# Eight PSUM banks and one order for five engines: another order of the items, and HGRN's state products made for two chunks at once in two banks

## The chip, the cores and the metric

One Trainium2 chip (trn2), all 8 of its cores. Every core runs the same program on its own part of the batch: one of the 8 prompts, and 16 of the 128 sample sequences. The time is device microseconds of the slowest core. Lower is better.

## The reference

One inference step of a trunk of two layers, d_model 1024, for a prompt group (8 sequences of 2048 tokens) and a sample group (128 sequences of 4 tokens that bring a state of their own).

```python
# layer 0: h = rmsnorm(x);  p = h @ w_in   -> u (S5), q, k, v, g (retention)
#   S5: 32 groups of 16 channels, each with a 64-wide complex diagonal state
#       s[t] = a * s[t-1] + B u[t];  y = gelu(Re(C s) + D u);  y * sigmoid(y @ glu_w + glu_b)
#   retention: 4 heads of 128, q and k turned by the rotary of their position, decay gamma_h,
#       in chunks of 128:  o = (q k^T * decay) v + q_dec (q @ S);  S = gamma^c S + k_dec^T v
#   x += concat(s5, rmsnorm(o) * silu(g)) @ w_out
# layer 1: h = rmsnorm(x);  p = h @ w_in   -> q, f, v, g
#   HGRN2: 8 heads, state 128x128, forget gate with a lower bound
#       o = (q k^T * mask) v + q @ S;  S = ef * S + k^T v;  rmsnorm(o) * silu(g)
#   x += o @ w_out
# behind each: x += (silu(conv3(h @ w_gate)) * (h @ w_up)) @ w_down     (d_ff 2816)
# final rmsnorm
```

The outputs are y of both groups and the last states of S5, of retention, of HGRN and of the convolution.

## The kernel before, in words

**Segments and stages.** The prompt is worked through in 4 segments of 512 tokens, s = 0 to 3. Segment 1 (SMP) also carries the core's 64 sample tokens: it is 576 columns wide and its products are made in two spans of 288. Layer 0's mixer is called "ab" (S5 and retention), layer 1's "c" (HGRN). `MIXERS` (L221) is the order of the eight mixer stages: ab0, ab1, c0, c1, ab2, ab3, c2, c3. From the second on, the MLP of another segment or layer is worked in between (`MLPS`, L222): during ab1 the MLP of segment 0's layer 0, during c1 that of segment 0's layer 1, and so on; the last MLP is the tail. Products run on TensorE in bf16 with the channels on the partitions and tokens as columns; weights come in 512 KB tiles on GpSimd's DMA queue, the small loads and the reordering of S5's results through DRAM go by SyncE's.

**One order for all engines.** `program_order` (L318) builds one list, ORDER, and each of the five engines goes down it and issues its share of every item. Within a mixer the items and their weights come from `ab_main` (L229) or from `c_main` and `c_step` (L268, L282); `merged` (L303) puts the pieces of the MLP between them in proportion to the weights. An MLP's pieces (`mlp_points`, L292) are G f (gate product of tile f of 22, then ScalarE's linear part of the convolution and VectorE's taps), U f (up product, ScalarE's silu, VectorE's product of both), and D half mo (down product of eight output tiles, for each half of the 22, and VectorE's addition to x). Each G, U or D piece of 512 columns is some 8 to 11 TensorE products.

**Items of ab.** xsq and xss: squares on ScalarE (L1948) and their sums on TensorE (L588); h: the normed input; u, qk, col0 and vg: input projections; rope and sincos: the angle on VectorE (`rope_dve`, L1155 to 1168, range reduction at 1124 to 1128, 1133 to 1135) from positions that `rope_sp` (L1145) loads, sine and cosine on ScalarE (L1140, 1142). For retention tile t of 128 tokens: sc (scores, and the transposed keys "ktr", L1531, L1536; mask and keys scaled on VectorE, L1547, 1551), o (L1568, 1569), kv (L1604; state's update on VectorE, L1614), yt (sum of squares and root on ScalarE, L1581, 1593, 1595; scaling on VectorE, L1630, 1636), ytr (transposes, L1648; copy, L1657). For S5 step t: sv (product with B, L1246; VectorE's rotation L1259, 1272 and the scan L1291; GpSimd's rotation back in `s5_out_pool`, L1306 to 1313, issued in the same item) and sy (L1328, 1336; skip L1350, GELU L1363). In ab0 alone the tables for S5 are made: ye (VectorE, L1024, two halves), tab (TensorE L1087, ScalarE L1096). "wait" is the place where the samples' work would be and weighs 16; "last" stores S5's last states; `unshuffle_sp` (L1206) brings y back from DRAM behind sy 1 and sy 3; glu (L1791, gates L1808, products L1823); then the eight "out" products (L1834), their addition to x and squares (L1844, L1850), and oss, the sum.

In segment 1 come the samples' items: s5s, s5y, and ru 0 to 15, one retention state each (`rets_unit_pe`, L1700: rq reads the state with the queries, L1711, and rkv makes the new one, L1715), in c1 the hu items (`hgs_unit_pe`, L2595).

**Items of c.** For each of two groups g of four heads (`c_own`, L261) F, V, G, Q, T: the projections (L2309, L2321) and transposes (L2425). Then eight chunks of 64 tokens. For chunk ch: kv (k^T v, L2463 to 2472, four products that contract over 64 rows, the lower or upper half of the array by the parity of the chunk; VectorE updates the state, L2484), o (L2499, 2506, for a pair of chunks together, at its even one what of the state stands), cast (ScalarE's bf16 copy of the state, L2515, which the next chunk's state update and o wait for). For each pair p: sc (scores, L2448; mask on VectorE, L2458) and ss (the sums of the squares, L2531; ScalarE's logarithm and exponential, L2541, 2543; VectorE's scaling L2549, and GpSimd's product L2559). The step of one chunk is

```python
p = [(("kv", g, ch), 4)]                                              # L284
if ch % 2 == 0 and ch > 0:
    p += [(("ss", g, ch // 2 - 1), 1)]
if ch % 2 == 1 and ch + 1 < HC:
    p += [(("sc", g, ch // 2 + 1), 1)]
return p + first + [(("o", g, ch), 2), (("cast", g, ch), 3)] + second
```

**Banks.** PSUM has eight banks of 128 x 512 fp32. Banks 0 to 2 turn over among the MLP's products; P0, P1, X, Y, Z (3 to 7) are the mixer's. `point_products` (L395) gives each product its bank; the bank table follows from it and ORDER (`bank_table`, L482). Before a product TensorE waits (`taken`, L502) for the signals that say that the bank's last use has been read; `TAKEN` (L381) names them:

```python
"ktr": ("r_kd",), "akv": ("r_state",), "sc": ("h_scm",), "ss": ("h_rs",), "kv": ("h_st",),
```

So behind an ss a bank comes free with ScalarE's exponential (h_rs), behind a sc with VectorE's mask (h_scm), behind a kv with the update of the state (h_st). Before, in c: sc and ss take X, kv Y, o Z or P1; in ab: v P0, g P1, asc Y, ktr and akv X, ao Z.

**Places in SBUF.** The mixers' buffers lie in one arena and share words by hand-made offsets; the rotary's scratch rr and rtmp lies where later q and k are (L2235).

## Time and profile before

| | before |
|---|---|
| median of 3 timed runs | 2376.21 us (2375.98 to 2376.40) |
| the profiled execution: its time | 2367.2 us |
| its span | 2365.7 us, core 6 (the cores 2347.2 to 2365.7) |
| granted TensorE clock, mean of a core | 0.900 to 0.908 |
| TensorE busy | 1827.3 us, 77% |
| VectorE, ScalarE, GpSimd busy | 56%, 42%, 20% |
| DMA | 283.83 MB, mean 120 GB/s |

How to read it: the profiled execution is one run of the program, and the rows are of its slowest core; its time is what the timed runs measure, for this one execution, and the span is what lies between its first and last instruction. A row of the timeline is start, duration, engine, line, operation, output and inputs, a count when several alike are taken together, and in brackets how long the engine had idled and what ended that. PE is TensorE (PEld its weight loads), DVE VectorE, ACT ScalarE, POOL GpSimd, SP SyncE; L588 is line 588 of the kernel before. The eight stages lie, in the trace, at 0 to 257 us (ab0), to 565 (ab1), to 835 (c0), to 1205 (c1), to 1490 (ab2), to 1742 (ab3), to 1985 (c2), to 2228 (c3), and the tail to 2366.

### The profile page before, as it was taken

What the parts mean: (1) busy time and instruction counts of PE and PEld (TensorE: products, weight loads), DVE (VectorE), ACT (ScalarE), POOL (GpSimd) and SP (SyncE); (2) the same over time, 40 slices, a digit from 0 to 9 for tenths busy, and PEclk for the clock granted to TensorE, in tenths of its full rate; (3) what the DMA queues carried; (4) which work ended last, traced back from release to release, by engine and by line L of the source; (5) the groups of instructions that cost most, each with busy time, mean ns of one, the idle gap of its engine ahead of it and who ended that gap; (6) DMA issues with size and microseconds to landing.
All of it is one profiled execution on the core that took longest, in us unless ns stands there. A gap on an engine that the chain in (4) does not pass through costs nothing.

```text
span 2365.7 us, 34951 instructions; the slowest of 8 cores (2347.2 to 2365.7 us)
## 1 busy us (share of the span) xinstructions
PE 1827.3 (77%) x10438; PEld 926.4 (39%) x10596; DVE 1332.5 (56%) x3180; ACT 985.6 (42%) x1890; POOL 471.9 (20%) x709
## 2 busy tenths in 40 slices
PE   5431888579898878777887866876698889888997
PEld 1220444225555644332254544333343334333343
DVE  7861555445545544455576573755556574556554
ACT  3331443225565653413355454432453455454422
POOL 2130012121212112233310220112112221222110
PEclk9755889799899989988999998998999999999999
DMA  7236535777565655577778646956576767675585
GB/s 147 62 50 145 92 68 91 150 164 133 101 112 97 106 101 90 88 162 170 169 151 204 110 80 134 185 102 115 107 130 103 129 104 125 107 129 99 121 147 120
DMA packets 161318, 283.83 MB, mean 120 GB/s; under 512 B 44000, under 2 KB 99424, under 8 KB 159584
## 3 DMA queue, kind: packets, MB, share of 16 engines
q0 software_dynamic: 59328, 211.84, 54.1%
q1 hardware_dynamic: 101808, 69.74, 10.3%
q8 instruction: 92, 1.51, 0.3%
q14 instruction: 90, 0.74, 0.1%
HBM read 461.04 MB, written 31.72 MB: 208 GB/s over the span
## 4 chain that ended last, share of the span: by engine, by line
PE 44%; DVE 20%; ACT 14%; issue 12%; DMA 8%; SPq 1%; DVEq 1%; POOL 0%; ACTq 0%; POOLq 0%; another core or an unknown queue 0%
PE ps L636 13%; PE ps L649 10%; PE ps L2309 6%; PE ps L1834 4%; PE ps L2321 2%; ACT arena L693 2%; DMA arena<-wgu 2%; DVE arena L735 2%; PE ps L1888 1%; DVE arena L783 1%; PE ps L1506 1%; DMA arena<-pos 1%; ACT L699 1%; DVE arena L1259 1%; DMA y_scr<-arena 1%
## 5 line engine op out<-in xcount | busy, mean ns | idle before, releaser
L636 PE MATMUL ps<-arena 128*128 128x512 bf16 (+1 forms) x3454 | 716.0, 357 | 91.0 <-DVE arena L735 46.2
L636 PEld LDWEIGHTS ps<-arena 128*128 128x128 bf16 x3520 | 341.2, 101 | 388.1 <-issue 151.9
L649 PE MATMUL ps<-arena 128*128 128x512 bf16 (+1 forms) x1732 | 339.6, 350 | 29.8 <-DVE arena L735 12.2
L693 ACT ACTIVATE arena<-ps,consts_sb 128x512 f32<-128x512 f32 (+1 forms) x220 | 156.6, 712 | 446.9 <-PE ps L636 327.0
L2309 PE MATMUL ps<-arena 128*128 128x512 bf16 (+1 forms) x943 | 207.0, 370 | 77.8 <-ACT arena L2757 33.3
L649 PEld LDWEIGHTS ps<-arena 128*128 128x128 bf16 x1760 | 170.9, 100 | 173.8 <-issue 46.3
L735 DVE TENSOR_TENSOR arena<-arena,ps 128x512 bf16<-128x512 f32 (+1 forms) x220 | 126.9, 589 | 162.2 <-ACT arena L699 125.1
L783 DVE SCALAR_TENSOR_TENSOR arena<-ps,consts_sb,arena 128x511 f32<-128x511 f32 x132 | 98.7, 748 | 195.2 <-ACT arena L693 195.0
L559 POOL DMA_DIRECT2D arena<-wgu x176 | 97.0, 552 | 555.9 <-PE ps L636 363.6
L746 DVE TENSOR_TENSOR x<-x,ps 128x512 f32<-128x512 f32 (+1 forms) x160 | 93.7, 592 | 156.3 <-PE ps L649 153.1
L2309 PEld LDWEIGHTS ps<-arena 128*128 128x128 bf16 x960 | 97.0, 104 | 175.6 <-issue 109.1
L1888 PE MATMUL ps<-arena 128*128 128x512 bf16 (+1 forms) x471 | 107.1, 379 | 32.5 <-DVE arena L2036 24.3
L699 ACT ACTIVATE arena<-arena 128x512 f32<-128x512 f32 (+1 forms) x176 | 112.8, 641 | 21.3 <-DVE arena L773 15.4
L1834 PE MATMUL ps<-arena 128*128 128x512 bf16 (+1 forms) x631 | 117.0, 345 | 4.6 <-ACT arena L598 4.1
L559 POOL DMA_DIRECT2D arena<-wd x96 | 52.8, 550 | 297.9 <-PE ps L636 214.9
L2484 DVE SCALAR_TENSOR_TENSOR Shg<-Shg,arena,ps 128x128 f32<-128x128 f32 x256 | 71.6, 342 | 58.8 <-PE ps L2472 53.5
L791 DVE SCALAR_TENSOR_TENSOR arena<-ps,consts_sb,arena 128x510 f32<-128x510 f32 x132 | 98.7, 747 | 5.0 <-DVE arena L783 0.5
L706 ACT ACTIVATE arena<-x 128x512 bf16<-128x512 f32 (+1 forms) x80 | 44.0, 554 | 136.9 <-DVE x L746 136.7
L588 PE MATMUL ps<-arena,mean 128*128 128x512 bf16 (+1 forms) x197 | 46.2, 360 | 63.4 <-ACT arena L1948 56.4
L606 DVE SCALAR_TENSOR_TENSOR arena<-x,consts_sb,arena 128x512 bf16<-128x512 f32 (+1 forms) x144 | 84.8, 642 | 16.8 <-ACT arena L598 16.8
L1834 PEld LDWEIGHTS ps<-arena 128*128 128x128 bf16 x640 | 62.6, 99 | 58.1 <-issue 9.0
L1888 PEld LDWEIGHTS ps<-arena 128*128 128x128 bf16 x480 | 48.5, 105 | 87.8 <-issue 58.5
(252 smaller groups left out, 2554.2 us busy)
## 6 DMA issues: line engine op xcount, KB each, us to landing
arena<-wgu POOLq DMA_DIRECT2D x176, 512.0 KB, 6.6
arena<-wd POOLq DMA_DIRECT2D x80, 512.0 KB, 6.7
arena<-wc POOLq DMA_DIRECT2D x64, 512.0 KB, 6.6
arena<-wab POOLq DMA_DIRECT2D x40, 512.0 KB, 7.9
...
```

Of the source, the lines that this page charges most:

```text
L559: K.nc.gpsimd.dma_start(out=K.f_ring[n % F_RING][:, 0:words], in_=src).then_inc(K.D["f_in%d" % (n % F_RING)](s, l, kind, i), 16)
L636: ins = mm(bank(K, use)[:, 0:n], lhsT=w[:, 0 if kind == "G" else 1, k, :], rhs=F.hF[:, k, c0:c0 + n], start=k == 0, stop=k == KT - 1)
L649: ins = mm(bank(K, use)[:, 0:n], lhsT=w, rhs=F.actT[:, j, c0:c0 + n], start=j == 0, stop=j == FH - 1)
L693: nc.scalar.activation(out=cb[:, c0:c0 + n], in_=b[:, 0:n], func=AF.Identity, bias=K.consts[:, cbo + f:cbo + f + 1], scale=K.consts[:, cw2 ...
L699: nc.scalar.activation(out=cb[:, 0:width(s)], in_=cb[:, 0:width(s)], func=AF.Silu).then_inc(S["f_silu"](s, l, f), 1)
L735: v.tensor_tensor(out=F.actT[:, f % FH, c0:c0 + n], in0=F.cb[f % 2][:, c0:c0 + n], in1=bank(K, ("fu", s, l, f, ci))[:, 0:n], op=ALU.mult). ...
L746: v.tensor_tensor(out=xv, in0=xv, in1=bank(K, ("fd", s, l, half, mo, ci))[:, 0:n], op=ALU.add).then_inc(S["f_x"](s, l, half, mo, ci), 1)
L783: v.scalar_tensor_tensor(out=cb[:, 1:SEGT], in0=b[:, 0:SEGT - 1], scalar=w1, in1=cb[:, 1:SEGT], op0=M, op1=A).then_inc(S["f_tap"]("one", s ...
L791: v.scalar_tensor_tensor(out=cb[:, 2:SEGT], in0=b[:, 0:SEGT - 2], scalar=w0, in1=cb[:, 2:SEGT], op0=M, op1=A).then_inc(S["f_conv"](*(("two ...
L1834: ins = K.nc.tensor.matmul(bank(K, use)[:, 0:n], lhsT=w[:, mo % 2, k, :], rhs=K.L.yT[:, k, c0:c0 + n], start=k == 0, stop=k == KT - 1)
L1888: ins = K.nc.tensor.matmul(bank(K, use)[:, 0:n], lhsT=w[:, j % 2, k, :], rhs=L.hT[:, k, c0:c0 + n], start=k == 0, stop=k == KT - 1)
L2309: ins = K.nc.tensor.matmul(bank(K, use)[:, 0:n], lhsT=w[:, i % 2, k, :], rhs=L.hT[:, k, c0:c0 + n], start=k == 0, stop=k == KT - 1)
```

## The change

Nine edits. (1) ab0's order is written out by hand (`ab_first`): both ye and tab ahead of the first S5 step, the S5 steps in a row, retention's tiles 2 and 3 behind the last sy. (2) rope and sincos of segments 1 and 3 move from the place behind "wait" to the end of the previous segment's main part, behind glu; ScalarE's gates lose their wait for the cosine; the positions are loaded at "last" of ab0 and at sy 3 of ab2, before the second unshuffle; rr and rtmp of segments 1 and 3 go to the arena's first words, VectorE's rope waits for the GELUs, and h 0 for the cosine. (3) ktr takes P0 instead of X. (4) In ab1 to ab3 yt comes before sv. (5) GpSimd's rotation back is an item of its own, sb, behind sv. (6) s5s weighs 14 instead of 4. (7) In c a step begins with ss, the kv products of two chunks are made at the even chunk, alternating between the row halves, into banks Y and X, and sc closes the odd step. (8) In segment 1's MLPs ScalarE's work on the gate of tile f + 1 is issued behind the silu of tile f (`gate_act`, with the body that `mlp_act` had). (9) The samples' state reads of two units are issued together at the even unit, once both states are loaded (in `rets_unit_pe` as shown, in `hgs_unit_pe` alike).

```diff
@@ ab_main
-    p += [(("col0",), 0 if s == 0 else 4), (("vg", 0), 2), (("sc", 0), 3)]
+    if s == 0:
+        return p + [(x, 1) for x in ab_first()]
+    p += [(("col0",), 4), (("vg", 0), 2), (("sc", 0), 3)]
...
-        if t >= 2 and s > 0:
+        if t >= 2:
             p += [(("sy", t - 2), 5)]
-        if t == NT - 1 and s == 0:
-            p += [(("tab",), 0)]
-        p += [(("sv", t), 6), (("yt", t), 2)]
-        if t < 2 and s == 0:
-            p += [(("ye", t), 0)]
-    if s == 0:
-        p += [(("ytr", NT - 1), 1), (("sy", 0), 5), (("sy", 1), 5)]
-    p += [(("sy", 2), 5)] + ([(("ytr", NT - 1), 1)] if s > 0 else []) + [(("last",), 0), (("sy", 3), 5)]
+        p += [(("yt", t), 2), (("sv", t), 5), (("sb", t), 1)]
+    p += [(("sy", 2), 5), (("ytr", NT - 1), 1), (("last",), 0), (("sy", 3), 5)]
...
-        p += [(("s5s",), 4)] + ru[0:3] + [(("s5y",), 4)] + ru[3:] + [(("rend",), 8), (("ytr", NT), 4)]
+        p += [(("s5s",), 14)] + ru[0:3] + [(("s5y",), 4)] + ru[3:] + [(("rend",), 8), (("ytr", NT), 4)]
...
+def ab_first():
+
+    def step(t):
+        return [("sv", t), ("sb", t)]
+
+    p = [("col0",), ("vg", 0), ("sc", 0), ("ye", 0), ("ye", 1), ("tab",), ("vg", 1), ("o", 0), ("kv", 0), ("sc", 1), ("yt", 0)]
+    p += step(0) + [("ytr", 0), ("vg", 2)] + step(1) + [("o", 1), ("kv", 1)] + step(2) + [("yt", 1), ("vg", 3)] + step(3) + [("sc", 2)]
+    p += [("sy", 0), ("sy", 1), ("ytr", 1), ("sy", 2), ("last",), ("sy", 3), ("o", 2), ("kv", 2), ("sc", 3), ("yt", 2), ("ytr", 2)]
+    return p + [("o", 3), ("kv", 3), ("yt", 3), ("ytr", 3), ("wait",), ("glu", 0)]
@@ c_step
-    p = [(("kv", g, ch), 4)]
-    if ch % 2 == 0 and ch > 0:
-        p += [(("ss", g, ch // 2 - 1), 1)]
-    if ch % 2 == 1 and ch + 1 < HC:
-        p += [(("sc", g, ch // 2 + 1), 1)]
-    return p + first + [(("o", g, ch), 2), (("cast", g, ch), 3)] + second
+    p = [(("ss", g, ch // 2 - 1), 3)] if ch % 2 == 0 and ch > 0 else []
+    p += [(("kv", g, ch), 4 if ch % 2 == 0 else 0)] + first + [(("o", g, ch), 2), (("cast", g, ch), 4 if ch % 2 == 0 else 3)] + second
+    return p + ([(("sc", g, ch // 2 + 1), 2)] if ch % 2 == 1 and ch + 1 < HC else [])
@@ program_order
-                at = [x for x, _ in main].index(m(("wait",)))
-                main[at + 1:at + 1] = [(("M", "ab", s + 1, (kind,)), 0) for kind in ("rope", "sincos")]
+                main += [(("M", "ab", s + 1, (kind,)), 0) for kind in ("rope", "sincos")]
@@ point_products
-        out += [(("asc", s, a[0]), Y), (("ktr", s, a[0]), X)]
+        out += [(("asc", s, a[0]), Y), (("ktr", s, a[0]), P0)]
...
-        out += [(("kv", s, *a), Y)]
+        if a[1] % 2 == 0:
+            out += [(("kv", s, a[0], a[1] + half), (Y, X)[half]) for half in range(2)]
@@ mlp_act
-    if kind == "G":
...
+    if kind == "G" and (s != SMP or a[0] % FH == 0):
+        gate_act(K, s, l, *a)
     if kind == "U":
...
         nc.scalar.activation(out=cb[:, 0:width(s)], in_=cb[:, 0:width(s)], func=AF.Silu).then_inc(S["f_silu"](s, l, f), 1)
+        if s == SMP and (f + 1) % FH != 0:
+            gate_act(K, s, l, f + 1)
@@ rope_dve
+    if s != 2 and s > 0:
+        K.dve.wait_ge(K.S["s_gelu"], s - 1, NT - 1, 1)
@@ rets_unit_pe
-    K.pe.wait_ge(K.D["s0_in%d" % (i % R_SLOTS)], "r", i)
     if a == 0:
         taken(K, ("rq", "r", h))
-    mm(bank(K, ("rq", "r", h))[32 * a:32 * a + 16, :], lhsT=L.qs32[:, h, 16 * a:16 * a + 16], rhs=flat(L.s0[i % R_SLOTS]), start=True, stop=True).then_inc(
-        S["r_o"](i), 1)
+    if i % 2 == 0:
+        for n in (i, i + 1):
+            K.pe.wait_ge(K.D["s0_in%d" % (n % R_SLOTS)], "r", n)
+        for n in (i, i + 1):
+            b = n % 4
+            mm(bank(K, ("rq", "r", h))[32 * b:32 * b + 16, :], lhsT=L.qs32[:, h, 16 * b:16 * b + 16], rhs=flat(L.s0[n % R_SLOTS]), start=True,
+               stop=True).then_inc(S["r_o"](n), 1)
@@ glu_act, h, the dispatch of items, the layouts
-    if s in (0, 2):
-        K.act.wait_ge(S["cos"], "rope", s + 1)
...
+        if k == 0 and s in (1, 3):
+            K.dve.wait_ge(S["cos"], "rope", s)
...
-    if kind == "sv":
+    if kind == "sb":
         s5_out_pool(K, s, *a)
...
-    if kind == "rope" and s != 2:
-        rope_sp(K, s)
...
+    if kind == "last" and s == 0:
+        rope_sp(K, 1)
+    if kind == "sy" and a[0] == NT - 1 and s == 2:
+        rope_sp(K, 3)
...
-    L.rr, L.rtmp = at(q0, [W0]), at(q0 + W0, [W0])
+    L.rr, L.rtmp = (at(q0, [W0]), at(q0 + W0, [W0])) if s in (0, 2) else (at(0, [W0]), at(W0, [W0]))
@@ hg_kv_pe
-    rows = slice(64 * (ch % 2), 64 * (ch % 2) + 64)
...
-    use = ("kv", s, g, ch)
-    taken(K, use)
+    if ch % 2 == 1:
+        return
...
+    for half in range(2):
+        taken(K, ("kv", s, g, ch + half))
     for h in range(HH):
         hs = slice(h * 128, (h + 1) * 128)
-        ins = K.nc.tensor.matmul(bank(K, use)[:, hs], lhsT=L.kktok[g][rows, ch // 2, hs], rhs=L.v[g][rows, ch // 2, hs], start=True, stop=True)
-    ins.then_inc(S["h_kv"](s, g, ch), 1)
+        for half in range(2):
+            rows = slice(64 * half, 64 * half + 64)
+            ins = K.nc.tensor.matmul(bank(K, ("kv", s, g, ch + half))[:, hs], lhsT=L.kktok[g][rows, ch // 2, hs], rhs=L.v[g][rows, ch // 2, hs],
+                                     start=True, stop=True)
+            if h == HH - 1:
+                ins.then_inc(S["h_kv"](s, g, ch + half), 1)
```

## Rows read from the trace of the kernel before

**Rows 1.** Windows of stages: PE, PEld, DVE, ACT, POOL, clock, DMA share, GB/s

```profile
0.00:257.00 257.00, 101.34 (x595) 46.78 (x602) 149.35 (x380) 78.18 (x158) 46.08 (x69) 0.69 0.49 96
...
1742.00:1985.00 243.00, 213.45 (x1085) 96.49 (x1104) 140.51 (x295) 120.80 (x175) 55.83 (x78) 0.96 0.69 117
```

**Rows 2.** The chain of waits, 186 to 250 us: start, us, what

```profile
191.85 30.95 DMA arena<-pos
...
244.80 5.23 PE ps L1834 x14
```

**Rows 3.** Timeline of all engines, end of ab0

```profile
190.22 5.62 PE L1791 MATMUL ps<-arena 128*128 128x512 bf16 x16 [13.71 <-DMA arena<-y_scr]
190.51 2.72 POOL L559 DMA_DIRECT2D arena<-wgu  x5 [23.67 <-DMA arena<-y_scr]
...
235.90 0.40 PE L588 MATMUL ps<-arena,mean 128*128 128x288 bf16 x1 [40.05 <-ACT arena L1948]
```

**Rows 4.** Timeline of all engines, tables and S5 in ab0

```profile
94.74 4.67 DVE L978 TENSOR_TENSOR arena<-arena 128x512 f32<-128x512 f32 x6
...
107.59 10.40 DVE L1024 TENSOR_TENSOR arena<-arena 128x1152 f32<-128x1152 f32 x6
...
148.32 1.41 PE L1087 MATMUL ps<-arena 64*16 64x128 bf16 x16 [0.78 <-DVE Sret L1614]
...
160.18 1.56 DVE L1291 TENSOR_TENSOR_SCAN arena<-mag,arena 128x64 f32<-128x64 f32 x8 [0.17 <-DVE arena L1259]
...
178.93 0.42 ACT L1363 ACTIVATE arena<-arena 128x256 bf16<-128x256 f32 x1 [0.35 <-DVE arena L1350]
```

**Rows 5.** TensorE's waits in ab1, 257 to 565 us: us, times, longest

```profile
PE ps L1711 <- DMA arena<-ret: 23.6, 4, 12.7
PE ps L636 <- DMA arena<-wgu: 11.5, 1, 11.5
...
PE ps L1536 <- DVE Sret L1614: 7.4, 2, 3.7
```

**Rows 6.** TensorE's waits in ab3, 1490 to 1742 us

```profile
PE ps L1568 <- DVE arena L1636: 11.0, 2, 7.9
PE ps L636 <- DMA arena<-wgu: 10.5, 1, 10.5
```

**Rows 7.** TensorE's waits in ab2, 1205 to 1490 us

```profile
PE ps L649 <- DVE x L746: 10.7, 2, 9.5
...
PE ps L1568 <- DVE arena L1636: 2.9, 1, 2.9
```

**Rows 8.** Timeline of one passage of c2

```profile
1906.44 0.38 PE L2531 MATMUL ps<-arena,mean 128*128 128x512 bf16 x1
...
1910.40 0.38 PE L2448 MATMUL ps<-arena 128*128 128x128 bf16 x4 [3.58 <-ACT arena L2543]
```

**Rows 9.** Short windows: of ACT (two), DVE, POOL; busy, clock, DMA share, GB/s

```profile
228.85:231.60 2.75, 2.68 (x3) 0.50 0.00 0
1392.50:1394.66 2.16, 2.16 (x10) 1.00 0.21 35
...
1388.50:1390.53 2.03, 2.03 (x7) 1.00 0.94 180
...
161.80:166.90 5.10, 4.54 (x8) 0.50 0.63 68
```

**Rows 10.** Timeline of TensorE, single tiles

```profile
410.84 0.40 PE L1328 MATMUL ps<-arena 128*128 128x64 bf16 x8
411.17 0.41 PE L1336 MATMUL ps<-arena 64*128 64x64 bf16 x16
...
461.75 1.03 PE L1711 MATMUL ps<-arena 128*16 128x512 f32 x2
...
1754.84 1.89 PE L636 MATMUL ps<-arena 128*128 128x512 bf16 x8
...
1860.64 0.40 PE L2472 MATMUL ps<-arena 64*128 64x128 bf16 x4
```

More of the change, by code:

```diff
@@ L1145, in rope_sp @@
 def rope_sp(K, s):
+    L = K.layouts["ab", s]
     if s == 1:
@@ L1149, in rope_sp @@
         K.sp.wait_ge(K.S["s_yps"], 2, NT - 1, 1)
-    K.nc.sync.dma_start(out=K.L.posf[:, 0:SEGT], in_=K.cpos_d).then_inc(K.D["pos_in"](s, 0), 16)
+    K.nc.sync.dma_start(out=L.posf[:, 0:SEGT], in_=K.cpos_d).then_inc(K.D["pos_in"](s, 0), 16)
     if s == SMP:
-        K.nc.sync.dma_start(out=K.L.posi, in_=K.pos_d).then_inc(K.D["pos_in"](s, 1), 16)
+        K.nc.sync.dma_start(out=L.posi, in_=K.pos_d).then_inc(K.D["pos_in"](s, 1), 16)
 def rope_dve(K, s):
@@ L2600, in hgs_unit_pe @@
         hgs_first_pe(K, g)
-    K.pe.wait_ge(K.D["s0_in%d" % (u % HSLOTS)], "h", u)
     if a == 0:
         taken(K, ("hq", "h", u // 4))
-    mm(bank(K, ("hq", "h", u // 4))[32 * a:32 * a + 16, :], lhsT=L.qs32[g][:, i, 16 * a:16 * a + 16], rhs=flat(L.s0[u % HSLOTS]), start=True,
-       stop=True).then_inc(S["hs_o"](u), 1)
+    if u % 2 == 0:
+        for n in (u, u + 1):
+            K.pe.wait_ge(K.D["s0_in%d" % (n % HSLOTS)], "h", n)
+        for n in (u, u + 1):
+            b = n % 4
+            mm(bank(K, ("hq", "h", u // 4))[32 * b:32 * b + 16, :], lhsT=L.qs32[g][:, i, 16 * b:16 * b + 16], rhs=flat(L.s0[n % HSLOTS]), start=True,
+               stop=True).then_inc(S["hs_o"](n), 1)
     K.pe.wait_ge(S["q_vm"], "h", u)
```

66 lines of the change are left out of this document (34 added, 32 removed).

## The prediction, made before the changed kernel was run

> **What bounds the kernel now.** I read the windows of the eight stages first [rows 1]. The reader is to see two kinds of stage. The first, ab0, has TensorE busy 101 of 257 us; a C stage such as c2 has it busy 213 of 243 us, so there every microsecond that TensorE waits is one of the total, unless another wait shrinks for it. Then the chain of waits of the stretch around 190 us [rows 2], with the timeline of the same stretch [rows 3]: the last wait of ab0 is not for arithmetic but for the positions' DMA, issued at 191.85 and landed 31 us later, because five 512 KB weight loads were issued at 190.51 and the S5 tables' stores just before. ScalarE takes the rotary's sine and cosine, then the GLU's gates, then the squares of the next segment, and TensorE stands from 195.8 to 235.9. Then the timeline of ab0's own work [rows 4], TensorE's waits in ab1, ab3 and ab2 [rows 5 to 7], one passage of c2 [rows 8], short windows that time one group of operations each [rows 9], and single tiles of TensorE [rows 10]. The profiled execution took 2367.2 us for a span of 2365.7; the median of the timed runs is 2376.2, 9.0 more. I make the sum on the execution's own terms and take it off the median.
>
> **The change part by part.** *(a) The rotary of segment 1, made behind the GLU, its positions loaded at "last".* Call T the start of the GLU's products, 190.2 now [rows 3]; the first output product starts at 244.8 [rows 2], T + 54.6. New: 5.6 products, an estimated 2.0 for the last gate and product of VectorE, 0.5 for the forget gate's three small ones: T + 8.1. VectorE's rotary needs 6.0 from the landing at 222.8 to the angle, ScalarE's table load, sine and cosine 2.7 more [rows 9]: T + 16.8. From the squares (TensorE's first sum starts at 235.9 [rows 3], the squares 0.6 ahead of it) to the output products it is 9.5, as now: T + 26.3. That takes off 28. The two DMAs now stand before the second unshuffle on SP (1.9 us of issues) but behind scan 3 alone, while the GELUs are still due: nothing. VectorE's new wait for the GELUs is over by then; the h products behind the cosine come later still.
>
> *(b) The hand-written order of ab0.* VectorE ends the tables at 99.4, runs both "ye" (2 x 10.4 and its gaps) to 120.9 [rows 4]; TensorE and ScalarE then make the eight "tab" groups, 8.1 us as from 148.32 to the sv products, to 129; a v/g pair (5), o, kv, sc and yt bring the first scan's inputs to 139.1. Each S5 step is then a chain: scan 1.6 [rows 4], GpSimd 4.9 to 5.1 [rows 9], the next scan: 6.6 each, so the scans end at 143.4, 150, 156.5, 163. Four skip steps, taken as 2.8 each with the last a little longer, and a GELU make 175.8; from the last GELU (178.93 + 0.42 [rows 4]) to T it is 10.85 now. T is 187: 3 off. The retention tiles 2 and 3 lie in the shuffle's shadow (done by 186.5); without it they would cost some 5.
>
> *(c) Retention's transposed keys in P0 instead of X.* The transposes waited 7.4 us in ab1 for the state's update [rows 5]; that wait goes. Late next: the transposes behind ytr's copy where both stand together (ScalarE copy 0.6 and two hand-overs, about 0.9, seven times), and vg1 right behind sc0 in ab1 (two products of 0.7, 1.6). Sum 5 off, between 0 and 10.
>
> *(d) yt ahead of sv.* o waits for yt 11.0 us in ab3 and 2.9 in ab2 [rows 6, 7], with VectorE in sv's 4.5 us. I take 9 of 13.9; the rest comes back as VectorE's wait for the root. Ends: 4 and 14.
>
> *(e) GpSimd's part of S5 as its own item, "sb".* GpSimd stood behind the scan and then did 4.9 us of work with weight loads queued behind; they went out in a burst, and TensorE waited 11.5 and 10.5 us for them in ab1 and ab3 [rows 5, 6]. Now two loads (of some ten in the burst) go ahead: about 5 us of DMA time each. 10 of 22 off, between 4 and 18.
>
> *(f) s5s weighs 14.* Three more MLP pieces stand before the first sample unit, of 1.7 us each (eight products, 1.89 shown with the last one's latency [rows 10]), under the first of the waits for states (23.6 us in four) [rows 5]: 5 off. The paired units need the later state's load a unit sooner: 3 us of new waits. An fp32 product of 512 columns is two instructions, 1.03 us [rows 10]; laid in two column groups the second may hide by half, 0.4 for each of 24 pairs, or not at all. Against that, HGRN's two kv products now follow each other in one bank, and the second waits for 1.1 of VectorE: I take nothing for these. (f) in all: 2 off, between 14 off and 10 on.
>
> *(g) The rotary of segment 3 behind ab2's GLU.* The MLP's last products no longer wait 9.5 us (9.5 is the longer of the two waits that make 10.7 [rows 7]); but 5.4 us of rotary, the cosine and the roots' 4.6, as estimated from ab0's, now stand between them and the output products. 5 of 9.5 off.
>
> *(h) ScalarE's gate work behind the silu, for segment 1.* The group takes 2.2 us [rows 9]. Before, up's second half waited for a group made as soon as its product was there; now that group waits for conv and silu of the tile ahead. The ring is conv 2.0 [rows 9], silu 0.9, first half of the gate group 1.1, up 1.3, product 0.7 (the last two my estimates for half of 576 columns): 6.0 us a tile instead of 4.5. In c0's second half TensorE has about 5 a tile: six tiles at 1 = 6 on; earlier silus give 1 back in ab2. 5 on, between 8 off and 15 on.
>
> *(i) The C stages.* A pair of kv products now takes banks Y and X at its start, and X was last taken by ss (or sc). The passage of c2 shows what such a hand-over costs: ss ends at 1906.8, ScalarE loads a table and takes logarithm and exponential, and sc starts 3.6 us later [rows 8]. A G or U piece in between hides 1.7, a D piece 2.4. In c2's new order two of the six pairs behind an ss have no piece, three a G or U, one a D: 3.4, 3.4, 1.9, 1.3, 0.6, 0.5 = 11. Three ss follow their sc at once (VectorE's product of the U piece 0.7, mask 0.7, hand-overs: 1.5), and kv0 of group 1 its sc: 6. Off: the piece now between ss3 and sc (1.7), waits that vanish as others catch up (about 3), and the overlap of the halves. For the last, the row pair in S5's output is nearest [rows 10]: 8 full-row products show 0.40 us, 16 on alternating row halves 0.41, so half the time a product. Four kv products show 0.40 too, 0.33 to the next kind's start; of that 0.23 hidden in each pair, 32 times, is 7 in all, 1.8 a stage. c2 and c3: 10 on each; c0 8 (longer pieces); c1 6, since it holds the HGRN units of the samples, in which TensorE waits for other engines anyway. Together 34 on, between 5 and 75.
>
> By the Trainium skill (TensorE: Matmul & The Clock Gate, Packing small matmuls) products on different row groups start about 4 ns apart; the trace agrees that halves overlap. Its page TensorEngine Tiling (Array Packing), PSUM Pressure, says that row tiles running together need different PSUM banks. That is the rule against this change: the second bank is X, and its price is (i), measured in the waits above; by that page the overlap alone would be a gain of up to 2x on these products.
>
> **Sum:** -28 - 3 - 5 - 9 - 10 - 2 - 5 + 5 + 34 = -23: 2376.2 becomes 2353.
>
> **The rivals.** *A, slower:* the bank X. If TensorE pays each of the 24 hand-overs in full (3.6 each, less 7 a stage hidden by pieces: 58) and each of the 16 sc neighbours with VectorE behind (1.6: 26), less 14 for overlap and the piece, (i) is 70: 2389. It decides from 57 on. For it: TensorE is the bound in c2 and c3. Against: every wait lets VectorE and ScalarE catch up. Chance 0.21. *B, more gain:* the waits of (i) merely take the place of those of c2's 30 us of idleness and (i) is 10: 2329. For it: small waits stand all along; against: most are not in the same place. 0.27. *C, the wait of ab0 comes back:* the gates, the roots or a late output weight hold TensorE as long, and (a) gives half: 2367. For it: the last output weight is still queued behind the five loads; against: the first six output products don't need it, and it would land 31 us after T. 0.08. *D, the change doesn't do what it says:* the paired products run one after the other; 7 back: 2360. The row pair speaks against it: 0.04.
>
> **How the numbers follow.** The forecast has 0.40. A measurement of this kernel can tell about 0.2% (5 us) from no change. Faster: the forecast, B and D, and C but for its slow end, 0.71; within 0.2%: 0.07, from C and A; slower: 0.22, A and a little of C. The range reaches up to A's 2389, and down to 2318, where B meets the far ends of (d) and (e).
>
> **What would show it.** TensorE's wait before the xss sums falls from 40 us to about 20, and the positions' DMA leaves the chain; no wait of the transposes for Sret; o waits for yt under 5 us; new waits "L of kv <- ACT of ss's exponential" and "ss <- mask" in all C stages, about 12 us in c2, whose length grows from 243 to about 253. Wrong it would be if kv pairs hardly wait, if output products of ab0 start after 225 us, or if ab1 to ab3 keep their weight waits.

## The result, and the profile after

The changed kernel takes **1.066 times** the time of before (95% interval 1.064 to 1.068): 2531 us against 2376, some 155 us slower, where 23 us faster was forecast, with 2318 to 2389 as the range. (The median of its four executions, 2579, holds two disturbed ones, which the ratio leaves out.)

The windows of the profile, from the first output product of one stage to that of the next, show one stage that gained and several that lost. Shown are ab0 (which gained), c0, ab2 and c2 of the changed kernel; the columns are those of [rows 1].

```profile
0.00:213.00 213.00, 91.70 (x552) 43.12 (x552) 140.63 (x365) 75.30 (x153) 37.94 (x67) 0.71 0.54 108
...
534.00:852.00 318.00, 247.19 (x1707) 161.49 (x1708) 152.69 (x368) 156.09 (x370) 55.48 (x78) 0.89 0.60 92
...
1269.00:1576.00 307.00, 227.94 (x1660) 153.72 (x1659) 172.31 (x458) 139.91 (x381) 45.76 (x81) 0.90 0.66 131
...
1820.00:2097.00 277.00, 222.42 (x1099) 97.61 (x1099) 140.00 (x292) 122.15 (x174) 56.30 (x78) 0.92 0.61 101
```

Cut in this way (each stage from one first output product to the next, the tail to the last instruction), the stages took, in us, on the slowest core, which is core 6 in both profiles:

| | ab0 | ab1 | c0 | c1 | ab2 | ab3 | c2 | c3 | tail |
|---|---|---|---|---|---|---|---|---|---|
| before | 244.8 | 305.3 | 269.5 | 368.6 | 284.6 | 251.8 | 241.1 | 243.6 | 156.5 |
| after | 213.2 | 321.2 | 317.3 | 417.5 | 306.2 | 244.8 | 276.3 | 276.4 | 157.1 |
| forecast of the difference | -31 | -10 | +14 | +6 | -10 | -12 | +10 | +10 | 0 |
| difference, core 6 | -31.6 | +15.9 | +47.8 | +48.9 | +21.6 | -7.0 | +35.2 | +32.8 | +0.6 |
| difference, mean of the eight cores | -30.1 | +12.5 | +49.1 | +40.6 | +22.9 | -4.6 | +33.0 | +34.0 | +0.6 |

(The forecast's terms put to stages: (h) and (i) as the prediction splits them, (c), (d) and (e) by the stages of the waits that they name, (f) to ab1, (g) to ab2.)

The cores of one execution differ among themselves: ab1 took 303 to 315 us before, ab3 240 to 252, and 251.8 is the longest of these. A stage of one core can so be read to some 5 us at best in these two. Where a later run changes a stage by less than that, the mean of the eight cores is given beside it.

**ab0 went as forecast.** The timeline of the changed kernel, where [rows 3] showed the 40 us wait:

```profile
186.37 2.72 POOL L563 DMA_DIRECT2D arena<-wgu  x5 [19.21 <-DMA arena<-y_scr]
186.74 6.40 PE L1810 MATMUL ps<-arena 128*128 128x512 bf16 x16 [0.82 <-ACT arena L1672]
...
195.52 0.43 DVE L1177 TENSOR_SCALAR arena<-arena 128x512 f32<-128x512 f32 x1
...
204.70 0.40 PE L592 MATMUL ps<-arena,mean 128*128 128x288 bf16 x1 [11.56 <-ACT arena L1965]
...
213.24 1.01 PE L1851 MATMUL ps<-arena 128*128 128x512 bf16 x2 [1.56 <-ACT arena L602]
```

T, the start of the GLU's products, is 186.7 (forecast 187), and the output products start at T + 26.5 (forecast T + 26.3). The rotary now starts at 195.5, behind the GLU's products, and the positions have left the chain of waits.

**c2 did not.** TensorE's waits in c2 of the changed kernel (engine, line, what it waited for: us in all, times, longest); L2330 is a projection, L2497 kv, L2446 a transpose, L2558 ss, L2469 sc, L2570 ss's exponential, L2479 the mask, L2788 the copy of Q:

```profile
PE ps L2330 <- ACT arena L2788: 11.5, 3, 6.9
PE ps L2497 <- ACT arena L2570: 10.5, 5, 4.2
PE ps L2446 <- DVE arena L2423: 8.0, 3, 3.6
PE ps L2558 <- DVE arena L2479: 5.2, 3, 2.5
PE ps L2497 <- DVE arena L2479: 4.3, 2, 3.0
PE ps L2330 <- ACT arena L2359: 4.2, 3, 3.0
```

The same of c2 before:

```profile
PE ps L2309 <- ACT arena L2757: 6.2, 2, 3.8
PE ps L2425 <- DVE arena L2402: 4.3, 2, 3.6
PE ps L2448 <- ACT arena L2543: 3.6, 1, 3.6
PE ps L2309 <- DVE arena L2436: 3.0, 1, 3.0
```

kv (L2497) waits 10.5 us for the exponential, as forecast (11), and the waits for the mask are 5.2 and 4.3; but the wait of Q's projections went from 6.2 to 11.5 and that of the transposes from 4.3 to 8.0, and those are no part of the pairing. One of the kv waits in full, in the timeline of the changed c2:

```profile
2070.43 2.54 PE L653 MATMUL ps<-arena 128*128 128x512 bf16 x11
2072.81 0.38 PE L2558 MATMUL ps<-arena,mean 128*128 128x512 bf16 x1
...
2073.93 0.63 ACT L718 ACTIVATE arena<-x 128x512 bf16<-128x512 f32 x1 [1.97 <-DVE x L758]
2074.58 1.28 ACT L2568 ACT_TABLE_LOAD   x1
2075.87 0.69 ACT L2568 ACTIVATE arena<-ps,consts_sb 128x512 f32<-128x512 f32 x1
2076.65 0.63 ACT L2570 ACTIVATE arena<-arena 128x512 f32<-128x512 f32 x1
...
2077.43 0.61 PE L2497 MATMUL ps<-arena 64*128 64x128 bf16 x8 [4.24 <-ACT arena L2570]
2077.97 4.88 PE L653 MATMUL ps<-arena 128*128 128x512 bf16 x11
```

TensorE has nothing but this pair to do between ss and the next piece; ScalarE is in a square of x (L718) until 2074.56, loads a table, takes logarithm and exponential, and only then is bank X free. The eleven products of 512 columns behind the wait take 4.88 us, where eleven took 2.54 ahead of it. The windows around it give the granted clock (the number ahead of the last two; 1.00 is 2.4 GHz, 0.50 is 1.2):

```profile
2066.00:2072.80 6.80, 6.80 (x39) 3.27 (x38) 3.31 (x8) 2.38 (x4) 1.06 (x2) 1.00 0.94 152
2077.43:2083.30 5.87, 5.87 (x28) 2.65 (x29) 2.11 (x6) 0.00 (x0) 1.15 (x1) 0.50 0.26 48
2084.00:2090.00 6.00, 6.00 (x33) 2.72 (x32) 2.26 (x6) 2.21 (x4) 1.12 (x2) 1.00 0.31 38
```

That is the second thing the sum left out. Granted clock in the whole of c2: 0.92, with 0.96 before.

### The profile page after: what moved, and what is told of

The parts are those of the page before. It is cut to its first block, busy times and chain, and to the rows that moved or that the text cites. A ratio compares the mean times of both kernels' runs of the same rounds, so it can differ in the third digit from the quotient of the medians.

```text
span 2530.1 us, 35083 instructions; the slowest of 8 cores (2500.4 to 2530.1 us)
## 1 busy us (share of the span) xinstructions
PE 1881.6 (74%) x10596; PEld 942.0 (37%) x10596; DVE 1334.0 (53%) x3180; ACT 990.0 (39%) x1893; POOL 466.9 (18%) x709
## 4 chain that ended last, share of the span: by engine, by line
PE 45%; DVE 20%; ACT 15%; issue 13%; DMA 5%; DVEq 1%; POOL 1%; SPq 1%; ACTq 0%; POOLq 0%
PE ps L640 14%; PE ps L653 11%; PE ps L2330 6%; PE ps L1851 4%; ACT arena L692 3%; PE ps L2342 2%; PE ps L1521 2%; DVE arena L795 2%; DMA arena<-wgu 1%; PE ps L1905 1%; DVE arena L747 1%; ACT L709 1%; ACT L2568 1%; DVE arena L1274 1%; DVE arena L610 1%
## 5 line engine op out<-in xcount | busy, mean ns | idle before, releaser
L640 PE MATMUL ps<-arena 128*128 128x512 bf16 (+1 forms) x3520 | 768.3, 372 | 139.7 <-ACT arena L692 88.1
L640 PEld LDWEIGHTS ps<-arena 128*128 128x128 bf16 x3520 | 353.2, 105 | 473.9 <-issue 239.0
L653 PE MATMUL ps<-arena 128*128 128x512 bf16 (+1 forms) x1760 | 349.2, 356 | 14.8 <-DVE x L758 7.1
L692 ACT ACTIVATE arena<-ps,consts_sb 128x512 f32<-128x512 f32 (+1 forms) x220 | 156.8, 713 | 421.1 <-PE ps L640 292.2
L2330 PE MATMUL ps<-arena 128*128 128x512 bf16 (+1 forms) x960 | 214.2, 377 | 94.4 <-ACT arena L2788 43.1
L747 DVE TENSOR_TENSOR arena<-arena,ps 128x512 bf16<-128x512 f32 (+1 forms) x220 | 129.3, 591 | 264.0 <-ACT arena L709 139.5
L653 PEld LDWEIGHTS ps<-arena 128*128 128x128 bf16 x1760 | 174.2, 101 | 166.3 <-issue 41.6
L2330 PEld LDWEIGHTS ps<-arena 128*128 128x128 bf16 x960 | 97.7, 105 | 198.6 <-issue 133.6
L709 ACT ACTIVATE arena<-arena 128x512 f32<-128x512 f32 (+1 forms) x176 | 112.1, 638 | 81.4 <-DVE arena L785 75.0
L1905 PE MATMUL ps<-arena 128*128 128x512 bf16 (+1 forms) x480 | 110.3, 385 | 26.4 <-DVE arena L2055 19.3
L1851 PE MATMUL ps<-arena 128*128 128x512 bf16 (+1 forms) x640 | 118.5, 347 | 10.0 <-ACT arena L602 10.0
L718 ACT ACTIVATE arena<-x 128x512 bf16<-128x512 f32 (+1 forms) x80 | 44.3, 556 | 148.4 <-DVE x L758 148.2
L2542 ACT CAST Shgb<-Shg 128x512 bf16<-128x512 f32 x64 | 39.5, 617 | 138.1 <-DVE Shg L2511 70.9
L1521 PE MATMUL ps<-arena 128*128 128x512 bf16 (+1 forms) x272 | 73.1, 430 | 20.5 <-DVE arena L2055 14.6
L1851 PEld LDWEIGHTS ps<-arena 128*128 128x128 bf16 x640 | 62.7, 99 | 64.8 <-issue 16.0
L1905 PEld LDWEIGHTS ps<-arena 128*128 128x128 bf16 x480 | 50.0, 107 | 82.7 <-issue 53.1
```

Of the source, the lines that this page charges most:

```text
L640: ins = mm(bank(K, use)[:, 0:n], lhsT=w[:, 0 if kind == "G" else 1, k, :], rhs=F.hF[:, k, c0:c0 + n], start=k == 0, stop=k == KT - 1)
L653: ins = mm(bank(K, use)[:, 0:n], lhsT=w, rhs=F.actT[:, j, c0:c0 + n], start=j == 0, stop=j == FH - 1)
L692: nc.scalar.activation(out=cb[:, c0:c0 + n], in_=b[:, 0:n], func=AF.Identity, bias=K.consts[:, cbo + f:cbo + f + 1], scale=K.consts[:, cw2 ...
L709: nc.scalar.activation(out=cb[:, 0:width(s)], in_=cb[:, 0:width(s)], func=AF.Silu).then_inc(S["f_silu"](s, l, f), 1)
L747: v.tensor_tensor(out=F.actT[:, f % FH, c0:c0 + n], in0=F.cb[f % 2][:, c0:c0 + n], in1=bank(K, ("fu", s, l, f, ci))[:, 0:n], op=ALU.mult). ...
L1521: ins = K.nc.tensor.matmul(bank(K, use)[0:rows, :], lhsT=L.hT[:, k, off:off + rows], rhs=w[:, k % 4, :], start=k == 0, stop=k == KT - 1)
```

## The experiments

All are compared by the ratio to the kernel before on the same chip; one hundredth is 24 us. The changed kernel stands at 1.0658. The stages of a run are those of its slowest core, unless the mean of eight is named.

**1. The gate order undone.**

```diff
-    if kind == "G" and (s != SMP or a[0] % FH == 0):
+    if kind == "G":
...
-        if s == SMP and (f + 1) % FH != 0:
-            gate_act(K, s, l, f + 1)
```

> Undone: ScalarE's gate work behind the silu (edit 8). The changed kernel has TensorE waiting 36.6 us in c0 and 51.5 us in ab2 for ScalarE's gate group (before: 9.2 and 37.4 for the whole ring of gate, conv and product). Theory 'the gate order costs far more than the 5 us of term (h)': c0 goes from 317 us to about 290, ab2 from 306 to about 285, all other stages stay within 3 us; in all some 45 us less, about 2485. Rival 'term (h) was right, these waits merely carry the name of what TensorE would wait for anyway': 5 us less, about 2525, with the waits in c0 and ab2 renamed but as long.

Measured: 1.0430 (1.0410 to 1.0449), 54 us less; c0 286.7 and ab2 282.8. Theory right, and term (h) of 5 us wrong by a factor of ten. The timeline of c0 in the changed kernel shows how (ScalarE and TensorE):

```profile
761.18 1.28 ACT L2568 ACT_TABLE_LOAD   x1 [4.17 <-PE ps L2558]
762.48 0.69 ACT L2568 ACTIVATE arena<-ps,consts_sb 128x512 f32<-128x512 f32 x1
763.26 0.63 ACT L2570 ACTIVATE arena<-arena 128x512 f32<-128x512 f32 x1
763.91 1.28 ACT L709 ACT_TABLE_LOAD   x1
...
765.20 0.68 ACT L709 ACTIVATE arena<-arena 128x576 f32<-128x576 f32 x1
...
766.28 0.59 ACT L692 ACTIVATE arena<-ps,consts_sb 128x288 f32<-128x288 f32 x1
...
767.02 1.36 PE L640 MATMUL ps<-arena 128*128 128x288 bf16 x5 [4.99 <-ACT arena L692]
```

The next MLP product needs a bank that only the gate's linear part (L692) frees. That stands behind the silu (L709), the silu's table load behind ss's exponential, and this behind its own table load: 5 us in which three engines wait for one. The forecast had put the ring together from conv, silu, gate and product alone, 6.0 us a tile, without the mixer's ScalarE work and the two table loads of 1.28 us, one ahead of ss's logarithm and one ahead of the silu. Two of the waits in c0 have an ss in them like this one; how the others divide is told below.

**2. The pairing undone, the order of the C step kept.**

```diff
-        if a[1] % 2 == 0:
-            out += [(("kv", s, a[0], a[1] + half), (Y, X)[half]) for half in range(2)]
+        out += [(("kv", s, *a), Y)]
```

with `hg_kv_pe` as before.

> Undone: the pairing alone (each chunk's kv products made at its own item into bank Y), with the new weights and places of ss, kv, cast and sc kept. Theory 'bank X': the waits of kv for ss's exponential (40.3 us in four stages) and for the mask (12.5) go, and with them some of the time that TensorE loses to a lower granted clock (0.92 instead of 0.96 in c2, 11 us more busy for the same products): c2 goes from 276 to about 255, in all 70 to 85 us less, about 2455. Rival 'the order': the loss comes with the new places of ss and sc (ss right behind its sc, the projections waiting for ScalarE), and the kv waits only take the place of others: c2 stays above 270, in all 15 us less, about 2515.

Measured: 1.0496 (1.0479 to 1.0514), 38 us less: between the two. c2 came to 261.1 and c3 to 262.8 (15 and 14 less), c1 to 405.6, c0 not at all (316.9: there TensorE waits 42.8 us for the gates, 36.6 in the changed kernel, in place of it). Both theories fell short: the pairing is 38 us, and much is left.

**3. All of the C edit undone**: as run 2, and

```diff
-    p = [(("ss", g, ch // 2 - 1), 3)] if ch % 2 == 0 and ch > 0 else []
-    p += [(("kv", g, ch), 4 if ch % 2 == 0 else 0)] + first + [(("o", g, ch), 2), (("cast", g, ch), 4 if ch % 2 == 0 else 3)] + second
-    return p + ([(("sc", g, ch // 2 + 1), 2)] if ch % 2 == 1 and ch + 1 < HC else [])
+    p = [(("kv", g, ch), 4)]
+    if ch % 2 == 0 and ch > 0:
+        p += [(("ss", g, ch // 2 - 1), 1)]
+    if ch % 2 == 1 and ch + 1 < HC:
+        p += [(("sc", g, ch // 2 + 1), 1)]
+    return p + first + [(("o", g, ch), 2), (("cast", g, ch), 3)] + second
```

> Undone: the pairing and the new order of a C step (all of edit 7). Either theory: c2 and c3 come back to 241 to 244, c1 to about 372, c0 to about 292 (what is left of it is the gate order): some 140 us less, about 2390. What is left between this and the kernel with the pairing alone undone is the price of the order: about 60 us by the theory 'bank X' (of it most the ss that waits for the mask, and the clock), 125 by the rival.

Measured: 1.0094 (1.0073 to 1.0114), 134 us less; c0 286.3, c1 375.8, c2 239.3, c3 242.3. So the order of the step, which the forecast had as ss behind sc inside a term of 6 us a stage, costs 95 us of the 134. This run has as many records of TensorE's products in c2 as the changed kernel, so the clock can be read from them. Groups of lines, c2 of this kernel (busy, mean ns of one, then idle before):

```profile
L642 PE MATMUL ps<-arena 128*128 128x512 bf16 x352 | 85.6, 390 | 0.8 <-DVE tails L811 0.8
L2332 PE MATMUL ps<-arena 128*128 128x512 bf16 x192 | 45.7, 385 | 11.7 <-ACT arena L2784 6.2 <-DVE arena L2459 3.0 <-ACT arena L2361 1.2
```

and c2 of the changed kernel:

```profile
L640 PE MATMUL ps<-arena 128*128 128x512 bf16 x352 | 88.9, 401 | 0.0
L2330 PE MATMUL ps<-arena 128*128 128x512 bf16 x192 | 51.8, 423 | 18.9 <-ACT arena L2788 11.5 <-ACT arena L2359 4.2 <-DVE arena L2457 2.2
```

The same 192 projections take 6.1 us more, the same 352 MLP products 3.3 more. Over the whole of c2, TensorE's busy time is 222.4 us for 1099 products against

```profile
1758.00:1998.00 240.00, 212.28 (x1099) 95.73 (x1100) 138.88 (x292) 120.67 (x174) 55.48 (x78) 0.97 0.71 117
```

that is 10 of the 37 us by which the two windows differ; 27 are idle time.

**4. Gate order and C edit both undone** (the edits of runs 1 and 3 together).

> Undone: the gate order and all of the C edit, so that the edits of the S5 and retention stages and the paired state reads are left. If the two edits undone are the whole loss beside what ab0, ab1 and ab3 show: ab0 213 (from 245), ab1 321 (from 305), c0 270, c1 370 (from 369), ab2 280, ab3 245, c2 and c3 241 to 244: about 2345, 31 under the kernel before. Rival 'the waits only move, and the stages of the kernel before are not to be had back with the new banks and units': over 2376.

Measured: 0.9908 (0.9893 to 0.9922): 2351 us, 22 under the kernel before. Stages 213.6, 320.6, 268.2, 375.8, 286.6, 244.7, 242.7, 240.3. The gate order is 44 us here (1.0094 less 0.9908), 54 beside the new C order: the two edits make each other worse. This kernel is the base of the next six and of run 12.

**5. The transposed keys in X again** (X for P0).

```diff
-        out += [(("asc", s, a[0]), Y), (("ktr", s, a[0]), P0)]
+        out += [(("asc", s, a[0]), Y), (("ktr", s, a[0]), X)]
```

> On the kernel without the gate order and the C edit (2351 us, 0.9908 of before; its ab1 takes 321 us, 305 before): the transposed keys back in X. Theory 'P0 costs more than X did': in ab1 the scores waited 10.3 us for ScalarE's copy of the transposed y (P0's last use), the value product 3.6 for VectorE's scaling of the keys, where before they waited 7.4 for the state's update: ab1 6 us shorter (315), about 2345. Rival (term (c) of the prediction): 5 us longer, 2356, with the waits for Sret back at 7 us in ab1 and 2 in ab2.

Measured: 0.9888 (0.9864 to 0.9912), 5 us less, though the intervals overlap; ab1 314.5, with the wait for Sret back at 6.3 us and that for ScalarE's copy of the transposed y (9.6) gone.

**6. The state reads one unit at a time** (`rets_unit_pe`, and `hgs_unit_pe` alike).

```diff
+    K.pe.wait_ge(K.D["s0_in%d" % (i % R_SLOTS)], "r", i)
     if a == 0:
         taken(K, ("rq", "r", h))
-    if i % 2 == 0:
-        for n in (i, i + 1):
...
+    mm(bank(K, ("rq", "r", h))[32 * a:32 * a + 16, :], lhsT=L.qs32[:, h, 16 * a:16 * a + 16], rhs=flat(L.s0[i % R_SLOTS]), start=True, stop=True).then_inc(
+        S["r_o"](i), 1)
```

> On the same kernel: the samples' state reads unit by unit again (edit 9 undone). Theory 'the pair waits for the later state': ab1 5 us shorter, c1 7 us shorter (in c1 the second unit's product waits for VectorE, 14.6 us in eleven waits against 6.1 before): about 2340. Rival 'the pair is worth its while': four instructions of the paired reads show the 1.04 us of two before, so 0.6 us of TensorE's time for each of 24 pairs comes back: 10 us longer, 2360.

Measured: 0.9872 (0.9854 to 0.9889), 9 us less. By the mean of the eight cores c1 is 4.1 us shorter and ab2 2.1, and ab1 the same (316.8 for 317.2). In c1 the products that make the units' new states waited 14.6 us for VectorE and 11.2 for GpSimd in the base (6.1 and 8.2 before the change), and wait 6.3 and 6.3 here. The pair does overlap, as its rival said. Two reads and then four, TensorE's timeline of the changed kernel (the two are [rows 10], 1.03 us):

```profile
488.43 1.04 PE L1730 MATMUL ps<-arena 128*16 128x512 f32 x4 [1.04 <-DMA arena<-ret]
```

but what it saves does not pay for these waits, to which ab1 adds one (the last product of the samples waited 8.3 us for VectorE in the base, 4.8 here).

**7. s5s at weight 4.**

```diff
-        p += [(("s5s",), 14)] + ru[0:3] + [(("s5y",), 4)] + ru[3:] + [(("rend",), 8), (("ytr", NT), 4)]
+        p += [(("s5s",), 4)] + ru[0:3] + [(("s5y",), 4)] + ru[3:] + [(("rend",), 8), (("ytr", NT), 4)]
```

> On the same kernel: s5s weighs 4 again. Theory 'the three MLP pieces ahead of the units are taken from under the later waits for states': no change within 3 us, TensorE's waits for the states' DMA in ab1 stay at 23 to 28 us in all. Rival (term (f)): ab1 5 us longer. Second rival: the later start of the units is what makes ab1 16 us longer: ab1 8 to 10 us shorter.

Measured: 0.9891 (0.9871 to 0.9910), 4 us less, within the uncertainty; ab1 is 314.8, 6 shorter than the base on the slowest core, but only 0.8 by the mean of the eight (316.4 and 317.2). The states' waits are 30.4 us with weight 4 and 26.9 with 14: term (f) saw them shrink rightly, by 3.5 of its 5. But the samples' last product waits 8.3 us for VectorE with weight 14, and 0.4 with 4.

**8. yt behind sv and sb again.**

```diff
-        p += [(("yt", t), 2), (("sv", t), 5), (("sb", t), 1)]
+        p += [(("sv", t), 5), (("sb", t), 1), (("yt", t), 2)]
```

> On the same kernel: yt behind sv and sb again in ab1, ab2 and ab3. By term (d) ab3 and ab2 become 9 us longer together (o waits for yt 11.0 and 2.9 us again), ab1 about the same: 2360. Rival: with yt first the sv products wait behind the mask and GpSimd's part comes later, which cost ab1 what ab3 gained: ab1 4 us shorter, ab3 7 longer, 2354.

Measured: 0.9903 (0.9879 to 0.9927), no difference. ab3 2.3 and ab1 6.2 longer, ab2 6.9 shorter (2.0, 4.2 and 4.7 by the mean of the eight cores). Term (d)'s 9 us were not there. In ab3 o waits 10.3 us for yt in this run and not at all in the base, but the base waits there 11.6 us for VectorE's copies of the convolution's tails, 6.3 here, and 3.6 for S5's results from DRAM, not at all here.

**9. Only the places of ss and sc, with the old weights.**

```diff
-    p = [(("kv", g, ch), 4)]
-    if ch % 2 == 0 and ch > 0:
-        p += [(("ss", g, ch // 2 - 1), 1)]
-    if ch % 2 == 1 and ch + 1 < HC:
-        p += [(("sc", g, ch // 2 + 1), 1)]
-    return p + first + [(("o", g, ch), 2), (("cast", g, ch), 3)] + second
+    p = [(("ss", g, ch // 2 - 1), 1)] if ch % 2 == 0 and ch > 0 else []
+    p += [(("kv", g, ch), 4)] + first + [(("o", g, ch), 2), (("cast", g, ch), 3)] + second
+    return p + ([(("sc", g, ch // 2 + 1), 1)] if ch % 2 == 1 and ch + 1 < HC else [])
```

> On the kernel without the gate order and the C edit (2351 us; c0 268, c1 376, c2 243, c3 240): only the places of ss and sc in a C step are the changed kernel's (ss at the head of the even step, sc at the end of the odd one, so ss stands right behind its neighbour sc and waits for VectorE's mask), with the old weights. Undoing the whole C edit gave 135 us back, the pairing alone 40; 95 are left for places and weights. Theory 'places': ss waits for the mask in every pair (5 us a stage) and ScalarE's logarithm, exponential and two table loads come into the way of what stands behind: c2 and c3 14 us longer each, c0 and c1 10 to 15: about 2400. Rival 'weights': 5 us a stage at most, 2365.

Measured: 1.0114 (1.0099 to 1.0129), 49 us more than the base; c0 +9, c1 +16, c2 +10, c3 +16. TensorE's waits in c2 of this kernel (L2549 is ss, L2476 the mask):

```profile
PE ps L2549 <- DVE arena L2476: 11.8, 6, 3.8
PE ps L2327 <- ACT arena L2779: 5.9, 2, 3.5
```

All six pairs pay, since nothing but two hand-overs stands between sc, mask and ss in one bank. The other waits of c2 are as in the base. The theory "places" held.

**10. Only the weights, with the old places.**

```diff
-    p = [(("kv", g, ch), 4)]
+    p = [(("kv", g, ch), 4 if ch % 2 == 0 else 0)]
...
-        p += [(("ss", g, ch // 2 - 1), 1)]
+        p += [(("ss", g, ch // 2 - 1), 3)]
...
-        p += [(("sc", g, ch // 2 + 1), 1)]
-    return p + first + [(("o", g, ch), 2), (("cast", g, ch), 3)] + second
+        p += [(("sc", g, ch // 2 + 1), 2)]
+    return p + first + [(("o", g, ch), 2), (("cast", g, ch), 4 if ch % 2 == 0 else 3)] + second
```

> On the same kernel: only the weights are the changed kernel's (kv 4 and 0, ss 3, sc 2, cast 4 and 3), with the old places. Theory 'places': under 4 us a stage, about 2360. Rival 'weights': the pieces of the MLP no longer stand between the projections Q, whose bank waits for ScalarE's copy and its table load (6.9 us once in c2 of the changed kernel, 3.8 before), and not between kv and o of the odd chunks: c2 and c3 10 to 15 longer each, c0 and c1 as much: about 2400.

Measured: 1.0013 (0.9995 to 1.0032), 25 us more than the base: c1 +18, c2 +5, c3 +6, c0 none. In c2

```profile
PE ps L2330 <- ACT arena L2782: 9.4, 3, 4.8
PE ps L2446 <- DVE arena L2423: 7.6, 3, 3.6
```

so most of what grew in these two lines of the changed kernel comes with the weights: kv at 0 and cast at 4 shift the pieces of the MLP, and two projections or a projection and its transpose, between which one stood, now follow each other. Half of the rival was right.

**11. The second bank of a pair P0 instead of X, in group 1 of c0, c2 and c3**, on the changed kernel.

```diff
-            out += [(("kv", s, a[0], a[1] + half), (Y, X)[half]) for half in range(2)]
+            out += [(("kv", s, a[0], a[1] + half), (Y, P0 if a[0] == 1 and s != SMP else X)[half]) for half in range(2)]
```

> On the changed kernel itself (2531 us): the second bank of a pair is P0 instead of X where P0 is unused, in group 1 of c0, c2 and c3. Theory 'bank X is the price of the pairing': there TensorE's waits of kv for the exponential (8.1 us in c2) and for the mask (3.0) go, and nothing comes in their place: c2 and c3 10 us shorter each (266), c0 7: about 2504. Rival 'the pair itself, both products ahead of the even o': 2531 unchanged.

Measured: 1.0492 (1.0472 to 1.0513), 39 us less, more than expected: c2 260.7, c3 259.8, c0 310.0. In c2

```profile
PE ps L2330 <- ACT arena L2788: 11.5, 3, 6.9
...
PE ps L2497 <- ACT arena L2570: 2.4, 2, 1.9
```

kv's wait for the exponential is 2.4 instead of 10.5 and that for the mask 1.3 instead of 4.3, while the projections' stays. A bank that nobody else used there, for half of the pairs of three stages, gives back as much as giving up the pairing (38). That half was enough because group 1 had most of the waits, 8.1 of 10.5 us in c2. The two sums are made of different stages: by the mean of the eight cores run 11 took 7 from c0, 15 from c2 and 16 from c3, run 2 8 from c1 and 14 each from c2 and c3. In c2 and c3, where both can be compared, the pair in a free bank is as short as no pair at all (259 and 261 us against 261 and 262). So the price of the pairing is the bank, not the pair.

**12. What is left when all that lost is undone** (the edits of runs 4, 5, 6 and 7 together): ab0's order, the rotaries behind the GLU, yt and sb.

> The kernel without the gate order, the C edit, the paired state reads, P0 for the transposed keys and the weight 14: what is left is ab0's order, the rotary behind the GLU, yt ahead of sv, and sb. If the parts add up (4, 10 and 4 us under 2351): about 2334, 0.983 of before. Rival: they share one wait in ab1 (the states' DMA, 24 to 30 us in each of those kernels), so that only the best counts: 2341.

Measured: **0.9832** (0.9817 to 0.9846), 2331 us: faster than both kernels. The three edits of 5 to 7, 18 us in sum, add up to 18 (each of the three is known to some 6 us, so that the fit is closer than it can be relied on). ab1 takes 305.5 us, as before the change, so what ab1 lost was in these three and not a debt from ab0's earlier end.

## Why the prediction was wrong

The runs take the loss apart in a row: what run 12 keeps is 40 us off; the edits of runs 5 to 7 put 18 on (run 4), the gate order 44 (run 3), the C edit 134 (the changed kernel). The sum is +156. Of these the forecast had 39 for the last two, (h) and (i), and that is where it failed.

**(a) and (b), ab0: right**, in size (-31.6 for -31) and in both steps: T 186.7 for 187, the outputs at T + 26.5 for T + 26.3. That T came out so closely is luck in part, as errors in (b) met: the first scan ended at 139.5 and not at 143.4; the last at 161.7 for 163 and the last GELU at 174.1 for 175.8; and from there to T it took 12.7 us and not 10.85. The last wait before T was not for S5's results but for ScalarE's copy of retention's transposed y (L1672 in the row of 186.74), which (b) had in the shuffle's shadow: it ends at 186.6, as forecast (186.5), with no slack left.

**(i), the C stages: the step that failed, +34 forecast, 134 measured.** The waits of kv for the exponential were sized well in c2 (11 and 10.5). What failed is the rest of the term, in three steps of it. *"Three ss follow their sc at once ... 6"*: with masks behind kv as well it is 9.5 in c2 of the changed kernel, and run 9 shows 11.8 for it alone; 49 us in four stages (run 9). *The weights* were not priced at all: the prediction looked only at which bank waits the new order makes, not at what the shifted pieces had kept apart; 25 us (run 10). *"Waits that vanish as others catch up (about 3)"* did not vanish: idle time in c2 is 27 us more than in run 3. And TensorE's clock has no place in the sum: 10 us more busy in c2 for the same products. The pairing itself measured 38, near the 34 that stood for everything. Pairing, places and weights are 112 us taken one by one; the other 22 of the 134 come only when they stand together, and no run shows in which wait. Nor was the pairing tried in the old order of the step. Rival A was the right side and the right bank, and stopped at 70, since it too added nothing but hand-overs to X and its masks.

By the Trainium skill (TensorEngine Tiling (Array Packing), PSUM Pressure) row tiles that run together need different PSUM banks. The pair's row agrees that the halves then do run together: eight products need 0.34 us from their start to that of the next product, and four of one half needed 0.33. In the timeline of the changed c2 (the form that showed 0.40 for four in [rows 10]):

```profile
1960.52 0.40 PE L2497 MATMUL ps<-arena 64*128 64x128 bf16 x8 [0.54 <-ACT arena L2570]
1960.86 2.55 PE L653 MATMUL ps<-arena 128*128 128x512 bf16 x11
```

So rival D is out too: the whole second half is hidden. It is 0.33 us a pair, some 10 us in all 32, against which the pairing as a whole cost 38.

**(h), the gate order: +5 forecast, 44 to 54 measured.** The step that failed is "the ring is conv 2.0, silu 0.9, first half of the gate 1.1 ...": it has nothing in it but the MLP. Of the 36.6 us that TensorE waits for the gate group in c0, about 6 are behind nothing on ScalarE but the silu and the group itself, as much as was forecast for c0. 9.9, in two waits, have ss's logarithm and exponential and two table loads ahead of them, as shown with run 1; 20.4, in six, have other work of the mixer (exponentials of the forget gate, the state's cast, squares) or the silu's own table load. In ab2 it is 12.9 of 51.5 with nothing ahead; 9.8, in two waits, have retention's root (logarithm and exponential), and the rest copies, GELUs and table loads. The silu that the group now follows comes late when ScalarE is in the mixer's work, and the gate's bank is held as long. In ab2, where "earlier silus give 1 back", the MLP's products waited 8.0 us for the gate group and 29.4 for VectorE's product before, and wait 51.5 and 8.4 now: 22.5 more. The C edit makes the gate order dearer (54 with it, 44 without).

**(c): -5 forecast, +5 measured** (not certain in size). The named next wait, behind ytr's copy, was right, its price of 0.9 each was not: 9.6 us in three waits in the base of run 5, the longest 5.7. In that one ScalarE made the state's cast, loaded a table and took a silu of the MLP before it came to the copy. The value product's wait for the keys, priced at 1.6, was 3.6.

**(f): -2 forecast, +13 measured** (9 in run 6, and 4 in run 7 that are not certain), about at its upper bound of 10 on. The pair hides fully, which was taken as nothing. The step that failed is the other thing taken as nothing, that of HGRN's two following kv products the second waits for VectorE: in c1 the waits of these products for VectorE went from 6.1 to 14.6 us (before and base), and those for GpSimd from 8.2 to 11.2.

**(d): -9 forecast, 0 measured. (e): -10 forecast.** The wait for weights in ab1 was 11.5 and is 11.3; in ab3 10.5 [rows 6] became 6.2. **(g): -5 forecast**: the MLP's longest wait for the addition to x fell from 9.5 to 4.4, and the output products now wait 8.4 for the root (L1851 behind L602), 2.2 before, which came in its place. Run 12 keeps (d), (e) and (g), for which 24 off were forecast, and shows by the mean of the eight cores ab1 303.6 (306.6 before), ab2 284.0 (283.8), ab3 244.3 (245.8): together 4 off. The slowest core alone shows 7 off in ab3, but there it is the longest of the eight before the change. Neither sb nor the rotary behind ab2's GLU was tried alone; ab2 with yt behind sv (run 8) is 279.8, 4.0 under before, so that (g) may have its gain there and (d) takes it back.

One thing is common to the misses: every gain behind a wait was taken at near its full size, and every new wait was offset by others that would vanish. It went the other way in (c), (d), (f), (h) and (i).
